# Accumulator load and first memory tile in another order, and twelve unread matmuls in four TensorE waits around the sample tile

### What does this kernel compute?

```python
def mix_outputs(x, u, s, o_b, g_a, g_b, w_out):        # gated MLP and sliding-window attention
    y = jnp.concatenate([rms_norm(u * s, g_a), rms_norm(o_b, g_b)], axis=-1) @ w_out
    return x + y

def memory_kv(mem, g_src, w_mk, w_mv):                 # 256 memory tokens: two tiles of 128
    mn = rms_norm(mem, g_src)
    return mn @ w_mk, mn @ w_mv                        # per head

def memory_attn(x, g, w_mq, w_mo, mk, mv):
    q = rms_norm(x, g) @ w_mq
    s = jnp.einsum('nlhd,nmhd->nhlm', q, mk) / math.sqrt(MEM_HEAD_DIM)
    return x + jnp.einsum('nhlm,nmhd->nlhd', softmax(s), mv) @ w_mo

def peer_ffn(x, g, w_q, keys, e_u, e_v):
    # top-16 experts of 16384 for each token and each of 8 heads; gate = softmax of their scores
    return x + sum_over_chosen(gate * gelu(e_u @ rms_norm(x, g)) * e_v)
```

### What does the change do?

- In stage a's last step the memory tile 0 is squared, scaled and transposed earlier on all engines, and TensorE runs its transposes and products between the sample tile's score transposes and its wait for the exponentials. `m_turn` is rearranged accordingly: tile 1's products come ahead of the sample tile's output projection, and other PSUM banks are used.
- `spare` issues matmuls of 512 columns whose results nobody reads: two in the wait for the sample bias, one ahead of the sample's projection, one after the sample scores, eight ahead of the first memory query projection.
- In stage b, the first tile's probability transposes come after the next tile's query projection instead of ahead of it.
- In the output stage's first quad, VectorE adds groups to `acc` ahead of each expert of the next quad instead of after it, and the first part of `acc` is loaded ahead of the last store of hidden values.

```diff
             c = slice(half_ * 512, half_ * 512 + 512)
             mm_sum(ps[0:pp, 2 + half_, :], [(yT[:, dc, 0:pp], wout[:, dc, c]) for dc in range(DC)], "a_out")
 
+    def spare(bank, n):
+
+        for m in range(n):
+            nc.tensor.matmul(ps[:, bank, :], ident, xres[:, 0, 0:512], start=True, stop=True)
+
     def a_pe(e, t, n):
         p = width(t)
         if t is not None and not (isinstance(t, int) and t == 0):
...
         last = isinstance(t, int) and t == LAST
         first = isinstance(t, int) and t == 0
         if last:
+            spare(4, 1)
             projected(e, t)
         if t is not None:
 
...
                         i = nc.tensor.matmul(o[:, :, c], kTa[r, WIN + b * DEC_L:WIN + (b + 1) * DEC_L], q,
                                              start=True, stop=True)
                 i.then_inc(sem("s_st"), 1)
+                spare(0, 1)
                 e.wait_ge(sem("s_st_sb"), 4)
                 for h in range(NH):
                     o = ps[0:SAMPLE, 4 + h // 2, (h % 2) * 256:(h % 2) * 256 + SKEYS]
...
                                             ident[0:DEC_L, 0:DEC_L])
                     if h % 2:
                         i.then_inc(sem("a_s"), 1)
+                m_transposes(e, 0)
+                m_products(e, 0)
             else:
                 for h in range(NH):
                     r = slice((h // 4) * HD, (h // 4 + 1) * HD)
...
                 e.wait_ge(sem("ws_ready"), 2)
             if n is not None:
                 e.wait_ge(sem("a_xT"), (n + 1) * 2)
+            if last:
+                e.wait_ge(sem("m_xT"), 2)
             w = wsSs if last else wsTs
             for g in range(GRP):
                 i = nc.tensor.matmul(ps[0:p, 0, g * 128:(g + 1) * 128], w[0:p, g, 0:p],
...
                     c = slice(kvh * 256, (kvh + 1) * 256)
                     nc.scalar.activation(STm[:, c], ps[:, 4 + 2 * kvh, 0:256], ACT.Copy).then_inc(sem("s_st_sb"), 1)
                     nc.scalar.activation(STn[:, c], ps[0:DEC_L, 5 + 2 * kvh, 0:256], ACT.Copy).then_inc(sem("s_st_sb"), 1)
+            if sample:
+                e.wait_ge(sem("a_rstd"), NT + 1)
+                m_square(e, 0)
             e.wait_ge(sem("a_stat"), t + 1)
             for h in range(NH):
                 nc.scalar.activation(sc[0:p, h, lo:hi], sc[0:p, h, lo:hi], ACT.Exp, bias=mx[0:p, 1, h:h + 1],
...
             else:
                 nc.scalar.activation(PT[:, 4:8, :, :].rearrange("p a b c -> p (a b c)"), banks(6, 2), ACT.Copy).then_inc(sem("a_ptA"), 1)
             if sample:
-                e.wait_ge(sem("a_rstd"), NT + 1)
-                m_square(e, 0)
+                m_square(e, 1)
                 e.wait_ge(sem("s_ot"), 1)
                 nc.scalar.activation(oTs[:], ps[0:HD, 6, :], ACT.Copy).then_inc(sem("s_ot_sb"), 1)
+                m_act(e, 0)
         if n is not None:
             np_ = width(n)
             for half_ in range(2):
...
         if isinstance(t, int) and t == LAST:
             e.wait_ge(sem("a_xn"), NT + 1)
             m_pool(e, ch, 0)
+            m_pool(e, ch, 1)
         if t is not None:
             e.wait_ge(sem("a_yssq"), (t + 1) * 2)
             seen(e, "pool_seen")
...
             nc.vector.tensor_scalar(mx[0:p, 1, :], mx[0:p, 0, :], -1.0, None, ALU.mult).then_inc(sem("a_stat"), 1)
         if n is not None and t is not None:
             a_scaled(e, n)
+        if sample:
+            e.wait_ge(sem("a_tx"), NT + 1)
+            m_scaled(e, 0)
         if t is not None and not first:
             for k in range(2):
                 c = slice(k * 512, k * 512 + 512)
                 e.wait_ge(sem("a_out"), (t - 1) * 2 + k + 1)
                 nc.vector.tensor_tensor(at(xres, t - 1)[0:pp, c], at(xres, t - 1)[0:pp, c], ps[0:pp, 2 + k, :],
                                         ALU.add).then_inc(sem("a_xmid"), 1)
+        if sample:
+            m_gained(e, 0)
         if n is not None:
             e.wait_ge(sem("a_tx"), n + 1)
             need(e, "a_qmm", n)
...
                 else:
                     i.then_inc(sem("a_yA"), 1)
             if sample:
-                e.wait_ge(sem("a_tx"), NT + 1)
-                m_scaled(e, 0)
+                m_scaled(e, 1)
         if t is not None:
             e.wait_ge(sem("a_exp"), (t + 1) * (NH + 1))
             ch(nc.vector.tensor_tensor(den[0:p, 1, :], mx[0:p, 3, :], den[0:p, 0, :], ALU.add))
...
             ch(nc.vector.tensor_tensor(vln[0:np_, :], vln[0:np_, :], lnrow[0:np_, 0, :], ALU.mult))
             nc.vector.tensor_tensor(vln[0:np_, :], vln[0:np_, :], lnrow[0:np_, 1, :], ALU.add).then_inc(sem("a_vln"), 1)
         if sample:
-            m_gained(e, 0)
+            m_gained(e, 1)
         if t is not None:
             e.wait_ge(sem("a_yrstd"), t + 1)
             ch.mark(nc.vector.tensor_scalar(yA[0:p, 0:512], yA[0:p, 0:512], rst[0:p, 1:2], None, ALU.mult))
...
 
     def m_turn(e):
 
-        m_transposes(e, 0)
-        m_products(e, 0)
-        e.wait_ge(sem("a_y_ready"), NT + 1)
-        pe_transposes(yA, banks(0, 2), SAMPLE, "a_yt")
         m_transposes(e, 1)
         m_keys(e, 0)
+        m_products(e, 1)
+        e.wait_ge(sem("a_y_ready"), NT + 1)
+        e.wait_ge(sem("m_xT"), 4)
+        pe_transposes(yA, banks(0, 2), SAMPLE, "a_yt")
+        m_keys(e, 1)
         e.wait_ge(sem("a_yT"), (NT + 1) * 2)
         for k in range(2):
             c = slice(k * 512, k * 512 + 512)
             e.wait_ge(sem("m_kv"), k + 1)
             mm_sum(ps[0:SAMPLE, 2 + k, :], [(yT[:, dc, 0:SAMPLE], wout[:, dc, c]) for dc in range(DC)], "a_out")
-        m_products(e, 1)
 
     def m_turn_dve(e):
         e.wait_ge(sem("a_yt"), NT + 1)
         e.wait_ge(sem("a_out"), NT * 2)
         for k in range(2):
             gained(yT, banks(0, 2), 1, SAMPLE, k * 4, 4).then_inc(sem("a_yT"), 1)
-        m_scaled(e, 1)
-        m_gained(e, 1)
+        b_scaled(e, 0)
         for k in range(2):
             c = slice(k * 512, k * 512 + 512)
             e.wait_ge(sem("a_out"), NT * 2 + k + 1)
...
                                  cst[0:DEC_L, C_ROW:C_ROW + SAMPLE], bias[0:DEC_L, 2 * k:2 * k + 2, 0:SKEYS],
                                  start=True, stop=True)
         i.then_inc(sem("s_bias_mm"), 1)
+        e.wait_ge(sem("a_y_ready"), NT)
+        spare(0, 2)
         e.wait_ge(sem("s_bias"), 8)
 
     def s_bias_dve(e):
...
     def m_transposes(e, m):
         e.wait_ge(sem("m_xn"), m + 1)
         if m == 0:
-            e.wait_ge(sem("s_ot_sb"), 1)
+            e.wait_ge(sem("a_yT"), NT * 2)
         else:
             e.wait_ge(sem("m_xT"), 2)
-        pe_transposes(xn, banks(6, 2), 128, "m_tx")
+            e.wait_ge(sem("a_yA"), NT + 1)
+        pe_transposes(xn, banks(0, 2), 128, "m_tx")
 
     def m_products(e, m):
         e.wait_ge(sem("m_xT"), (m + 1) * 2)
...
             e.wait_ge(sem("a_xmid"), NT * 2)
             e.wait_ge(sem("a_q"), NT + 1)
         else:
-            e.wait_ge(sem("m_kT"), 1)
+            e.wait_ge(sem("s_ot_sb"), 1)
         for k, w in enumerate((wmk, wmv)):
-            mm_sum(ps[:, 2 + 2 * m + k, :], [(xT[:, dc, :], w[:, dc, :]) for dc in range(DC)], "m_mm")
+            mm_sum(ps[:, 2 + 4 * m + k, :], [(xT[:, dc, :], w[:, dc, :]) for dc in range(DC)], "m_mm")
 
     def m_keys(e, m):
         e.wait_ge(sem("m_kv"), m * 2 + 1)
         if m == 0:
+            e.wait_ge(sem("a_ptV"), NT + 1)
+        else:
             e.wait_ge(sem("a_o_ready"), NT + 1)
         for h in range(MH):
-            i = nc.tensor.transpose(ps[:, 4 + 3 * m, h * 128:(h + 1) * 128], mkv[:, m, 0, h * 128:(h + 1) * 128], ident)
+            i = nc.tensor.transpose(ps[:, 5 - m, h * 128:(h + 1) * 128], mkv[:, m, 0, h * 128:(h + 1) * 128], ident)
         i.then_inc(sem("m_ktr"), 1)
 
     def m_square(e, m):
...
     def m_act(e, m):
         for k in range(2):
             e.wait_ge(sem("m_mm"), m * 2 + k + 1)
-            nc.scalar.activation(mkv[:, m, k, :], ps[:, 2 + 2 * m + k, :], ACT.Copy).then_inc(sem("m_kv"), 1)
+            nc.scalar.activation(mkv[:, m, k, :], ps[:, 2 + 4 * m + k, :], ACT.Copy).then_inc(sem("m_kv"), 1)
 
     def m_keys_act(e, m):
         e.wait_ge(sem("m_ktr"), m + 1)
-        nc.scalar.activation(mkT[:, :, m * 128:(m + 1) * 128], ps[:, 4 + 3 * m, :].rearrange("p (h t) -> p h t", h=MH),
+        nc.scalar.activation(mkT[:, :, m * 128:(m + 1) * 128], ps[:, 5 - m, :].rearrange("p (h t) -> p h t", h=MH),
                              ACT.Copy).then_inc(sem("m_kT"), 1)
 
     def m_pool(e, ch, m):
...
         else:
             e.wait_ge(sem("m_mm"), 2)
         for k in range(2):
-            gained(xT, banks(6, 2), 3, 128, k * 4, 4).then_inc(sem("m_xT"), 1)
+            gained(xT, banks(0, 2), 3, 128, k * 4, 4).then_inc(sem("m_xT"), 1)
 
     ORD = [0, NT] + list(range(1, NT))
 
...
     def b_steps():
         real = lambda i: i if 0 <= i <= NT else None
         return [(real(i - 2), real(i - 1), real(i), real(i - 4)) for i in range(NT + 3)]
+
```

(46 more changed lines are left out.)

### What does the profiler show before the change?

How to read it: one execution, slowest core, us unless ns; L and a number is a source line. 1 busy time by engine, 2 the same in 40 slices (tenths; PEclk the granted TensorE clock), 3 DMA queues, 4 the chain that set the end, 5 groups by cost and what they waited for, 6 DMA issues and landing times.

```text
span 4215.2 us, 56180 instructions
## 1 busy us (share of the span) xinstructions
PE 4146.2 (98%) x22038; PEld 3640.9 (86%) x22038; DVE 2401.5 (57%) x4596; ACT 1284.7 (30%) x2696; POOL 412.0 (10%) x262
## 2 busy tenths in 40 slices
PE   8999899999999999999999999899999999999999
PEld 5666567899999999999999999888888888888887
DVE  2333114313999866788887882355555555555554
ACT  2222112211222225666666663211111111111111
POOL 0000000111222121111111111000000000000000
PEclk9999799999999999999999999999999999999999
DMA  5000131111222223433343445655555555555552
GB/s 192 0 0 0 59 135 33 50 41 43 92 93 90 86 93 123 156 144 137 152 162 154 159 162 169 191 133 146 134 140 135 145 135 140 140 140 140 140 140 74
DMA packets 386592, 484.85 MB, mean 115 GB/s; under 512 B 290720, under 2 KB 308648, under 8 KB 383208
## 3 DMA queue, kind: packets, MB, share of 16 engines
q1 hardware_dynamic: 383976, 411.43, 32.5%
q10 hardware_dynamic: 2448, 71.30, 4.0%
HBM read 329.78 MB, written 153.89 MB: 115 GB/s over the span
## 4 chain that ended last, share of the span: by engine, by line
PE 97%; DMA 1%; DVE 1%; ACT 1%; issue 0%; SPq 0%; ACTq 0%; POOL 0%; DVEq 0%; POOLq 0%
PE ps L334 47%; PE ps L1154 41%; PE ps L1192 3%; PE ps L1170 1%; PE ps L328 1%; DMA xres<-x 1%; PE ps L389 0%; DMA gate_in<-gates 0%; PE ps L929 0%; PE ps L947 0%; PE ps L415 0%; PE ps L467 0%; PE ps L922 0%; PE ps L942 0%; DMA toeplitz_rows<-PT 0%; PE ps L465 0%
## 5 line engine op out<-in xcount | busy, mean ns | idle before, releaser
L1154 PE MATMUL ps<-xh,uh 128*128 128x364 f32 (+1 forms) x3456 | 1137.6, 329 | 1.1 <-ACT uh L1230 1.1
L1154 PE MATMUL ps<-xl,uh 128*128 128x364 f32 (+1 forms) x3456 | 1136.4, 329 | 0.0
L1154 PE MATMUL ps<-xh,ul 128*128 128x364 f32 (+1 forms) x3456 | 1135.3, 329 | 0.0
L1518 DVE TENSOR_TENSOR acc<-acc,ps 128x512 f32<-128x512 f32 x576 | 391.7, 685 | 647.3 <-PE ps L334 647.3
L334 PE MATMUL ps<-vh,w 128*128 128x512 f32 x2176 | 680.4, 389 | 0.0
L1154 PEld LDWEIGHTS ps<-xh,uh 128*128 128x128 f32 x3456 | 650.4, 188 | 4.5 <-issue 3.0
L1154 PEld LDWEIGHTS ps<-xl,uh 128*128 128x128 f32 x3456 | 650.2, 188 | 0.2 <-issue 0.2
L1154 PEld LDWEIGHTS ps<-xh,ul 128*128 128x128 f32 x3456 | 649.5, 188 | 0.0
L1312 POOL TENSOR_TENSOR ul<-ur,uh 128x1024 fp32r<-128x1024 f32 x144 | 354.6, 2463 | 1523.5 <-ACT uh L1230 1523.5
L334 PEld LDWEIGHTS ps<-vh,w 128*128 128x128 f32 x2176 | 408.3, 188 | 85.6 <-issue 0.8
L334 PE MATMUL ps<-vl,w 128*128 128x512 f32 x1152 | 448.1, 389 | 0.0
(11 more groups left out here) (237 smaller groups left out, 4699.9 us busy)
## 6 DMA issues: line engine op xcount, KB each, us to landing
hidden_after_gelu<-hid SPq DMA_DIRECT2D x128, 544.0 KB, 3.0
gates<-gs ACTq DMA_DIRECT2D x17, 4096.0 KB, 11.3
act_in<-hidden_after_gelu SPq DMA_DIRECT2D x128, 544.0 KB, 5.8
gate_in<-gates SPq DMA_DIRECT2D x128, 544.0 KB, 7.3
ur<-u_t SPq DMA_DIRECT2D x128, 512.0 KB, 4.4
vr<-v_w SPq DMA_DIRECT2D x128, 512.0 KB, 3.5
ur<-wq SPq DMA_DIRECT2D x16, 512.0 KB, 4.2
win<-w_in SPq DMA_DIRECT2D x2, 2048.0 KB, 13.6
```

Source lines behind the costliest of these rows:

```text
L1154: i = nc.tensor.matmul(ps[:, h_bank(like, k), 0:w], lhsT, rhs, start=(m == 0), stop=(m == len(parts) - 1))
L1518: nc.vector.tensor_tensor(acc[:, slot(t), c], acc[:, slot(t), c], ps[:, k % O_BANKS, :], ALU.add).then_inc(sem("added"), 1)
```

### How long did it take before?

| what | value |
|---|---|
| time, median of 3 runs | 4212.82 us (4212.35 to 4214.74) |
| profiled execution, time / span | 4217.02 / 4215.2 us |
| TensorE (PE) busy | 4146.2 us, 98% |
| VectorE (DVE) / ScalarE (ACT) busy | 2401.5 / 1284.7 us |
| share of the chain that ended last: PE | 97% |
| mean granted TensorE clock, share of full speed | 0.987 |
| granted clock 400 to 450, 450 to 500 us | 0.86, 0.64 |
| granted clock 500 to 550, 550 to 600 us | 0.89, 0.80 |
| granted clock 570 to 585 us | 0.50 |
| load of wmq, issue to landing | 8.4 us |
| PE's longest wait at the start of the output stage (ps L334, for DVE's acc L1518) | 11.8 us |

### What happened to the run time?

Run time stayed within half a per cent, down by 0.36%.

| | before | after |
|---|---|---|
| time, median of 6 runs | 4213.05 us (4211.88 to 4214.74) | 4197.84 us (4195.94 to 4200.51) |
| profiled execution, time / span | 4217.02 / 4215.2 us | 4198.09 / 4196.3 us |
| mean granted clock | 0.987 | 0.991 |

The ratio is 0.9964, with a 95% interval of 0.9952 to 0.9976: the kernel is 15.2 us faster, inside the forecast range. The profiled execution of the kernel before took longer than any of its six runs, 4 us more than their median, so the two traces lie further apart than the medians.

The account below looks back on a forecast made before the run. TensorE was taken to bound nearly the whole span (97% of the chain). About 10 us from the turn and about 7 us from the output quad made 17 us off 4212.8, so 4196 us, range 4186 to 4207.

Parts of the forecast that it names:

- The second wait of the turn: Turn, 5.4 us wait for first memory probabilities: second tile's query projection fills it and saves about 6 us more at full speed.
- The first wait of the turn: Turn, 5.8 us wait for sample exponentials: first memory tile's products fill it, against about 7 us new wait for wmq.
- The unread matmuls: Turn: eight run inside the new wait of about 7 us for wmq; the others cost or give about 1 us.
- The value products at half clock: Turn, sample tile: the sample's value products probably stay at half clock; no size given.
- The output stage: First output quad, about 2,700 us: 11.8 us bank wait nearly goes, next quad waits about 5 us; gain about 7 us.

### Why was the prediction right, and which of its terms were not?

**Main cause.** The gain of 15.2 us comes from two reordered steps. In memory attention the first tile's probability transposes stood ahead of the second tile's query projection, so TensorE waited 5.4 us for the softmax, its granted clock fell to 0.50, and about 20 us of matmuls behind the wait ran at half clock (0.50 to 0.52 from 570 to 590 us). With the projection ahead of the transposes, the stretch from the first query projection to the sample scores took 21.6 us instead of 35.8. This order alone, put into the kernel before, brought it from 4212 to 4198.0 us; put back in the changed kernel, it raised the time from 4197.8 to 4210.2 us. The second step is in the output stage, where VectorE's sums now come ahead of its experts and the accumulator's first part is loaded earlier: about 6 us, and with this stage alone put back the changed kernel took 4203.0 us. Together, without the moved memory tile and without any unread matmul, the two took 4192.1 us.

**The second wait of the turn.** The turn is the passage from token mixing to memory attention, about 435 to 590 us in the kernel before; its second wait is the one for the softmax. The prediction said that the reordered transposes would save the 5.4 us wait and about 6 us of half clock in the projection, 11.4 us in all. The mechanism was right and the term too small: the stretch lost 14.2 us. The projection gave 13.55 - 7.09 = 6.5 us, the wait 5.4, but the other matmuls behind the wait ran at half clock too and were left out of the sum: probability transposes 1.97 to 0.89 us, next transposes 1.71 to 0.88, the first products of probabilities and values 3.08 to 2.02, together 3.0 us. A new wait of 0.9 us for the copied probabilities took a little back. The rule to draw is that half clock has to be priced over every instruction from the end of the wait to the point at which the clock returns, here from 570 to about 590 us, and not over the one that is moved.

The Trainium skill ("TensorE: Matmul & The Clock Gate", Part 1, "HAM oscillation") says that a TensorE which waits too long between bursts of matmuls drops to its lower clock and starts the next burst there. This case's trace agrees: in the kernel before the granted clock was 0.93 in the 5 us of the wait and 0.50 from 570 to 585 us, 2.4 and 1.2 GHz being its two levels.

**The first wait of the turn.** The prediction let the first memory tile's products fill the 5.8 us wait for the sample tile's exponentials, and charged about 7 us of new wait for the load of the query weights (wmq), which the second tile's products had covered. Both happened: the 5.8 us wait disappeared, and with the eight unread matmuls taken out TensorE waited 8.0 us for wmq. So it was right that this exchange gives about nothing: the stretch from the last prompt tile's matmuls to the first memory query projection took 120.5 us after and 120.0 before, and over all the kernels 117.3 to 120.5 with the moved memory tile and 115.4 to 120.0 without. The removed wait came back as other waits: 3.1 us for the scaled memory tile, and the wait for wmq.

**The unread matmuls.** The prediction gave the eight ahead of the query no price beyond the wait in which they run, and the other four about 1 us either way. Taking the eight out cost 2.3 us of half clock in the projection and changed the time to 4194.6 us, taking the four out to 4197.4 us, against 4197.8 with all twelve. So this was right. An expectation of 7 to 12 us for the eight, written ahead of that run, was wrong: it took the clock to stay low as long as it had behind the softmax wait.

**The value products at half clock.** The prediction had the sample's value products (probabilities times values, in the sample tile's step) stay at half clock. Half of them did not: they took 9.0 us instead of 11.2 (498.5 to 507.5 us), since they now follow the memory tile's products at full clock. The 2 us are not seen in the length of that part of the turn, for the second memory tile's products behind them started at half clock in this trace and took 15.79 us. In the kernel with only the output stage put back, which has the same instructions there, they took 14.00 us.

**The output stage.** The prediction let TensorE's 11.8 us wait for free PSUM banks in the first quad nearly go, charged about 5 us ahead of the second quad for the late fourth expert, and summed to 7 us. Measured were 4.55 us for that wait and 6.0 us less in the output stage (1532.5 to 1526.5 us); with only this part put back as before the time rose to 4203.0 us. Right in mechanism and in size.

**The sum.** Forecast were 17 us: 10 for the turn and 7 for the output. The two traces show 13.7 for the turn and 6.0 for the output, then 1.7 us less up to the turn and 2.5 us more between the sample scores and the end of the hidden blocks, where TensorE's work is that of the kernel before. That makes 18.9 us between the two spans, and 15.2 us between the medians, as the profiled execution of the kernel before was a long one. The two reordered steps without the rest of the change gained 21.1 us (4213.2 to 4192.1 us). That the forecast of 4196 us met 4197.8 is thus partly chance: the second wait was priced 3 us too low, and what the whole change falls short of its two steps, some 5 us by the medians, was in no term; its cause stays open.

### What carries over to other kernels?

A wait is worth its length plus what everything behind it loses by half clock until the clock returns; here 5.4 us of waiting cost about 14. The cheapest cure was to swap two steps of TensorE's list so that ready work fills the wait: it needed no new matmuls and no moved loads. Before a larger rearrangement is built around a wait, look at what the moved work had been covering: here it had covered a load of 8 us, and the exchange gave nothing.

### What did the runs show that was not expected?

- Two waits of similar length had very different costs. Behind 8.0 us without a matmul the clock was 0.50 in the window from 550 to 555 us and already 0.87 in the next, while the first query projection ran. Behind 5.4 us it stayed at 0.50 from 570 to 585 us, while the second one ran, with PE and PEld shown as busy for 5.00 of 5 us from 575 on. What makes the difference stays open. The loss was read from the granted clock of each stretch, and could not have been read from the length of the wait.
- The same instructions between the start of the turn and the first query projection took 115.4, 117.2 and 120.0 us in three kernels that are alike there, and 117.3 to 120.5 us in three that have the new order and all twelve matmuls. In the kernel before, for one, the projection ahead of the sample scores took 17.06 us, and 15.39 in the kernel with the probability order alone. The Trainium skill ("TensorE: Matmul & The Clock Gate", Part 1, "What's actually happening") says that the gate's view of activity isn't tied to the kernel's start, so that the number of slow matmuls differs from run to run. The traces agree as far as they show where the clock rises: the windows of these two kernels from 440 to 445 us had 0.50 and 0.54, those from 445 to 450 us 0.51 and 1.00. A part that is worth less than such scatter can't be judged by one profile.
- In the hidden blocks TensorE waited 2.2 us once ahead of a block without a releaser in the profile, where it had waited 1.1 us for ScalarE before. The changed kernel with its output stage put back showed it too (2.1 us), the one with the probability order put back did not (1.4 us). It is about 1 us of the 2.5 us that this part of the kernel took longer, and what causes it stays open.
